# A hybrid decoder layer on eight cores: trailing sums of the pool group taken before the u projection, and hi and lo products of the first FFN in turn

## The chip, the cores and the metric

One Trainium2 chip; the program runs on 8 cores at once. Each core computes 64 of the 512 tokens and reads all weights for itself; nothing passes between cores. The time is that of the slowest core in device microseconds. Before the change the median of 3 runs is 273.23 us (272.88 to 273.28).

## The reference

Everything is float32. Cut to what matters here (D_MODEL 1024, D_FF 2816, windows 2, 4, 8, 16; four pool groups of 128 channels):

```python
h = rms_norm(x, ffn1_norm);  x = x + 0.5 * swiglu(h, ffn1_w_gate, ffn1_w_up, ffn1_w_down)
h = rms_norm(x, mix_norm);   z = h @ w_in          # [u 512 | q 512 | k 128 | v 128]
pool_y = causal_pool_mixer(u, pool_w, pool_scale)
attn_y = sliding_window_sink_attention(rms_norm(q), rms_norm(k), v, sinks)   # window 128
x = x + concat[rms_norm(pool_y), rms_norm(attn_y)] @ w_out
h = rms_norm(x, ffn2_norm);  x = x + 0.5 * swiglu(h, ffn2_w_gate, ffn2_w_up, ffn2_w_down)
x = x + sigmoid(rms_norm(x, ple_norm) @ w_ple_gate) * (p @ w_ple_proj)

def causal_pool_mixer(u, pool_w, pool_scale):
    for g, win in enumerate((2, 4, 8, 16)):
        c = jnp.cumsum(ug, axis=1)
        count = jnp.minimum(pos + 1, win)
        d = (c - c_shifted_by_win) / count - ug     # trailing mean minus token
    y = einsum('bsgc,gcd->bsgd', d, pool_w) * pool_scale
```

The trailing mean is linear in u, and u is linear in h. So it may be taken of u after the projection, or of h before it.

## The kernel before

**Tokens.** A core holds 192 tokens transposed (`x_t`, channels on partitions): 128 of the halo and its own 64. FFN 1 runs on all 192, since the attention and the pool windows look back; everything behind the mix runs on the own 64.

**Weights.** They come as a stream of 160 chunks of 128x1024 float32 (512 KB), in the order of their use, on SyncE's queue (L352), into a ring of 45 slots: 34 of its own, 8 in the space of FFN 1's activations, and 3 (`HI_LATE`) in the space of the rounded weights `hi` once FFN 1 is over. `slot_plan` lays them out, and a load waits on `w_used`, the count of chunks that TensorE is done with.

**FFN 1 (chunks 0 to 65).** Weights and activations are split into a rounded part and a rest, `hi` and `lo`, in fp32r. ScalarE makes `hi` of a chunk (L398), VectorE `lo` (L584). For each block of 128x128 weights TensorE runs a hi product (`hi_product`, 384 columns: hi and lo of the activations) and a lo product (`lo_product`, 192 columns). `gate_up` takes blocks two at a time: hi, hi, lo, lo. The down projection does the same for the two blocks `kk` of each output. The first three chunks go in passes: 8 hi products, then 8 lo products.

**The mix.** TensorE's order is written out by hand. First `own_tokens`: for each k of 8 the q projection of the own tokens on one half of the array's columns (64 wide, 512 columns stream), k and v on the other half (256 columns), and four products of the p projection on the half of k and v. Behind k = 5 stand four matmuls of one column that sum squares over partitions (`mix_stat`), for three token ranges: halo, `LATER` (tokens 64 to 191), own. ScalarE makes reciprocal roots of them (`rstd_nat`). Then k and v of the halo (`KV_BANK`), then `project_u(k)`: the 128 tokens of LATER as stationary operand, 512 columns, 8 matmuls, placed between the turns of q and k (L795), the mask and the scores (L942, L951). ScalarE scales and stores u (`u_f`, L497), and four matmuls with `bands` (L984), a matrix of 1/count less the unit, give d, turned, at once; ScalarE stores it as `d_t`, and `pool_w` follows (L994).

float32 matmuls of this stage (L873, `tile`) take two passes each in the trace: a row x8 is 4 matmuls.

VectorE in the mix: sums of squares of q and k (L653, L655), their scaling (L658 to L662), the same for the halo's k (L665 to L668), the query matrix (L673), the softmax (L682 to L695). ScalarE stands between: reciprocal roots (L404, L405), k turned (`k_t`, L484), exponentials (L492).

**FFN 2 and the last gate** are float32, own tokens stationary on both column halves (`both`).

## Time and profile before

| | |
|---|---|
| median of 3 runs | 273.23 us |
| profiled execution | 273.26 us; span of its slowest core (core 1) 271.4 us, so 1.9 us lie around the span |
| spans of all cores | 268.2 to 271.4 us |
| TensorE busy | 262.3 us, 97% of the span |
| VectorE, ScalarE busy | 143.8 us, 127.6 us |
| transfers | 85.93 MB; the queue of weights is busy in 94.5% of the span |
| chain that ended last | TensorE 88% of the span, transfers 5% (at the start), VectorE 3% |

A busy TensorE here may be one whose matmuls still drain; how fast it goes is read from the distance of starts. A stage is read by who waits for whom at its end: in FFN 1 and FFN 2 TensorE starts without a gap, in the mix it waits now and then for VectorE or ScalarE.

### The profile page before, as it was taken

Reading aid. Unit: us, or ns where it says so; the run is one execution under the profiler, and the core shown is the slowest. Engines: PE = TensorE matmul, PEld = TensorE weight load, DVE = VectorE, ACT = ScalarE, POOL = GpSimd, SP = SyncE. Lnnn points to the kernel's source line nnn. Section 1 sums busy time; section 2 is a strip of 40 time slices with the busy share of each in tenths; the row PEclk is TensorE's granted clock in tenths of the full one; section 3 lists DMA queues with packets and bytes.
Section 4 is the critical chain, followed back from the end, with each engine's and each line's share of the span. In section 5 each row is a group of like instructions: output and inputs, shape, how many; then the busy total and the mean of one; then the engine's idle time right before and its main releaser. Section 6 shows DMA issues by size and latency. Waiting matters only on the chain.

```text
span 271.4 us, 4415 instructions; the slowest of 8 cores (268.2 to 271.4 us)
## 1 busy us (share of the span) xinstructions
PE 262.3 (97%) x1811; PEld 215.5 (79%) x1811; DVE 143.8 (53%) x240; ACT 127.6 (47%) x224; POOL 2.8 (1%) x11
## 2 busy tenths in 40 slices
PE   8888999999999999999999999999999999999992
PEld 8888999999999999999999995667433334666672
DVE  2778998988898989885555344362320101000012
ACT  4858776776767676684444133644202010300031
POOL 0000000000000000000000020000000000000000
PEclk9999999999999999999999999999999999999998
DMA  6989999999999999999999999999999999999921
GB/s 155 324 301 346 330 339 332 348 343 330 343 332 334 328 339 332 342 326 343 330 336 344 349 334 333 328 335 339 327 345 333 336 343 337 336 337 328 318 86 39
DMA packets 14899, 85.93 MB, mean 317 GB/s; under 512 B 1696, under 2 KB 2080, under 8 KB 6816
## 3 DMA queue, kind: packets, MB, share of 16 engines
q1 hardware_dynamic: 14880, 85.66, 94.5%
q8 instruction: 14, 0.23, 0.3%
q14 instruction: 5, 0.04, 0.1%
HBM read 85.39 MB, written 0.26 MB: 316 GB/s over the span
## 4 chain that ended last, share of the span: by engine, by line
PE 88%; DMA 5%; DVE 3%; ACT 1%; SPq 1%; issue 0%; DVEq 0%
PE bank L786 33%; PE bank L873 33%; PE bank L791 18%; DMA twice<-in_weights 5%; PE bank L795 2%; DVE lo L584 1%; SPq L352 1%; PE bank L975 1%; PE bank L951 0%; ACT hi L398 0%; DVE gate_up L610 0%; DVE gate_up L615 0%; PE bank L994 0%; PE bank L989 0%; PE bank L984 0%
## 5 line engine op out<-in xcount | busy, mean ns | idle before, releaser
L786 PE MATMUL bank<-h,hi 128*128 128x384 f32 x352 | 93.1, 350 | 2.9 <-DVE lo L584 1.2
L584 DVE TENSOR_TENSOR lo<-twice,hi 128x1024 fp32r<-128x1024 f32 x66 | 80.3, 1222 | 17.8 <-ACT hi L398 17.4
L398 ACT ACTIVATE hi<-twice 128x1024 fp32r<-128x1024 f32 x65 | 68.1, 1052 | 19.4 <-PE bank L791 16.0
L791 PEld LDWEIGHTS bank<-h,lo 128*128 128x128 f32 x352 | 62.5, 188 | 0.0
L791 PE MATMUL bank<-h,lo 128*128 128x192 f32 x352 | 62.3, 262 | 0.0
L786 PEld LDWEIGHTS bank<-h,hi 128*128 128x128 f32 x352 | 53.8, 192 | 3.7 <-ACT hi L414 1.3
L873 PE MATMUL bank<-twice,h_f 128*64 128x512 f32 (+5 forms) x278 | 53.1, 475 | 0.0
L786 PE MATMUL bank<-act,hi 128*128 128x384 f32 x176 | 47.3, 350 | 0.0
L873 PEld LDWEIGHTS bank<-twice,h_f 128*64 128x64 f32 (+1 forms) x278 | 24.5, 143 | 20.7 <-issue 18.1
L791 PEld LDWEIGHTS bank<-act,lo 128*128 128x128 f32 x176 | 31.9, 188 | 0.0
L791 PE MATMUL bank<-act,lo 128*128 128x192 f32 x176 | 31.8, 262 | 0.0
L786 PEld LDWEIGHTS bank<-act,hi 128*128 128x128 f32 x176 | 26.7, 192 | 0.0
L758 DVE SCALAR_TENSOR_TENSOR act_nat<-bank,stat,gate_s 128x512 f32<-128x512 f32 (+1 forms) x3 | 2.1, 706 | 33.7 <-PE bank L873 33.7
L427 ACT ACTIVATE part_lo<-bank 128x384 f32<-128x384 f32 x22 | 10.7, 485 | 13.3 <-PE bank L791 13.3
L610 DVE TENSOR_TENSOR gate_up<-bank,part_lo 128x384 f32<-128x384 f32 x22 | 12.2, 555 | 5.8 <-ACT part_lo L427 5.8
L873 PE MATMUL bank<-twice,act 128*64 128x256 f32 x128 | 14.9, 380 | 0.0
L615 DVE TENSOR_TENSOR gate_up<-gate_up,rstd 128x384 f32<-128x384 f32 x22 | 12.3, 558 | 3.5 <-DVE gate_up L610 0.6
L873 PE MATMUL bank<-raw,h_f 128*64 128x512 f32 (+3 forms) x90 | 13.9, 433 | 0.0
L434 ACT ACTIVATE silu<-gate_up 128x192 f32<-128x192 f32 x22 | 8.0, 364 | 10.7 <-DVE gate_up L615 10.7
L873 PEld LDWEIGHTS bank<-twice,act 128*64 128x64 f32 x128 | 9.1, 137 | 4.6 <-issue 0.2
L550 ACT ACTIVATE gate_s<-bank,stat 128x512 f32<-128x512 f32 (+1 forms) x3 | 2.0, 652 | 21.2 <-PE bank L873 21.2
L873 PEld LDWEIGHTS bank<-raw,h_f 128*64 128x64 f32 x90 | 5.9, 137 | 6.2 <-issue 5.6
(139 smaller groups left out, 162.2 us busy)
## 6 DMA issues: line engine op xcount, KB each, us to landing
twice<-in_weights SPq DMA_DIRECT2D x63, 1024.0 KB, 25.4
raw<-in_weights SPq DMA_DIRECT2D x22, 512.0 KB, 18.3
twice<-in_weights SPq DMA_DIRECT2D x12, 512.0 KB, 14.5
consts<-in_consts SPq DMA_DIRECT2D x1, 672.0 KB, 34.2
table_x<-in_x SPq DMA_DIRECT2D x1, 412.0 KB, 3.7
table_x<-in_x SPq DMA_DIRECT2D x1, 384.0 KB, 5.5
out<-x_nat SPq DMA_DIRECT2D x2, 64.0 KB, 2.0
out<-x_nat SPq DMA_DIRECT2D x4, 32.0 KB, 2.0
```

Source lines behind the costliest of these rows:

```text
L352: sp.dma_start(dst, src).then_inc(raw_loaded[SIGNAL[c]], 16)
L398: nc.scalar.activation(hi_slot(c)[:], raw[SLOT[c]], ACT.Copy).then_inc(w_hi_act, 1)
L427: nc.scalar.activation(part_lo[:], psum[:, 2 * b:2 * b + 2, TOK:2 * TOK], ACT.Copy).then_inc(gu_copied, 1)
L434: nc.scalar.activation(silu[:], gate_up[:, 0, :], ACT.Silu).then_inc(silu_done, 1)
L584: nc.vector.tensor_tensor(lo[SLOT[c]][:], raw[SLOT[c]], f32(hi_slot(c)[:]), ALU.subtract)\
L610: link(nc.vector.tensor_tensor(gate_up[:], psum[:, 2 * b:2 * b + 2, 0:TOK], part_lo[:], ALU.add))
L615: nc.vector.tensor_tensor(gate_up[:], gate_up[:], rstd1[:].unsqueeze(1).broadcast_to([P, 2, TOK]), ALU.mult).then_inc(gu_scaled, 1)
L786: return nc.tensor.matmul(dst[:, 0:2 * TOK], parts(c, col, P)[0], x.rearrange("p a t -> p (a t)"), start=first, stop=last)
L791: return nc.tensor.matmul(dst[:, 0:TOK], parts(c, col, P)[1], x[:, 0, :], start=False, stop=last)
L795: return nc.tensor.transpose(dst, src, ident[rows, rows])
L873: return nc.tensor.matmul(dst, x, raw[SLOT[c]][:, col:col + n], start=first, stop=last)
L975: ins = nc.tensor.matmul(pv[rows, :], v_f[0:keys, n, rows], p[:, two, rows], start=n == 0, stop=n == 1)
```

## The change

Two edits of order and one of method:

- FFN 1: `gate_up` and the down projection issue hi and lo of one block in turn (`weights_stationary`). The down projection, but for its last chunk of each half, also goes over `kk` outside and outputs inside. The first three chunks stay in passes.
- The pool group: `near_x` is h of the 16 tokens ahead of the own ones and the own 64, scaled by their rstd; `window[g]` are its sums over 2, 4, 8, 16 tokens by doubling (five VectorE operations over all 8 k), and `finish_window(g)` scales the first 16 tokens by win/count (a new constant of 64 columns, where `bands` had 256), divides by win and takes the token off. u is then projected from the 64 finished tokens of each group: `project_u(pair, k)`, 64-wide stationary operands on both column halves, 128 columns. `bands` goes; two turns take its place.
- With it the sums of squares move from behind k = 5 to behind k = 2 of `own_tokens`; the LATER one goes, and one of 80 columns over all partitions comes; ScalarE makes `rstd_near` first. `HI_LATE` falls from 3 to 2 (the windows need the room).

The core of the diff:

```diff
-ACT_SLOTS, HI_LATE = 8, 3
+ACT_SLOTS, HI_LATE = 8, 2
...
+            rsqrt(rstd_near[:], bank[STAT_BANK][:, 8:8 + NEAR + OWN], D).then_inc(near_rstd, 1)
+            rsqrt(rstd_nat, bank[STAT_BANK][:, 0:2], D).then_inc(mix_rstd, 1)
...
-            nc.scalar.activation(u_f[:], bank[U_BANK], ACT.Copy, scale=rstd_nat[:, 1:2]).then_inc(u_ready, 1)
+            nc.scalar.activation(d_rows[:], bank[U_BANK][:, 0:2 * P], ACT.Copy).then_inc(u_ready, 1)
...
+            dve.wait_ge(near_rstd, 1)
+            link(nc.vector.tensor_tensor(near_x[:], h_f[:, :, P - NEAR:TOK],
+                                         rstd_near[:].unsqueeze(1).broadcast_to([P, KD, NEAR + OWN]), ALU.mult))
+            last, back = near_x[:], 1
+            for g in range(G):
+                length = last.shape[2]
+                link(nc.vector.tensor_tensor(window[g][:], last[:, :, length - widths[g]:length],
+                                             last[:, :, length - widths[g] - back:length - back], ALU.add))
+                last, back = window[g][:], 2 * back
...
+            def finish_window(g):
+                own = window[g][:, :, widths[g] - OWN:widths[g]]
+                link(nc.vector.tensor_tensor(own[:, :, 0:NEAR], own[:, :, 0:NEAR],
+                                             start_scale[:, g, :].unsqueeze(1).broadcast_to([P, KD, NEAR]), ALU.mult))
+                nc.vector.scalar_tensor_tensor(own, own, 1.0 / POOL_WINDOWS[g], near_x[:, :, NEAR:NEAR + OWN],
+                                               ALU.mult, ALU.subtract).then_inc(window_ready, 1)
...
-                for first in range(0, KD, 2):
-                    for k in (first, first + 1):
-                        hi_product(bank[c % 4], c, k * P, h[:, k], k == 0)
-                    for k in (first, first + 1):
-                        ins = lo_product(bank[c % 4], c, k * P, h[:, k], k == KD - 1)
+                    ins = weights_stationary(bank[c % 4], c, k * P, h[:, k], k == 0, k == KD - 1, part)
...
-                for i in range(HALF):
-                    for kk in range(2):
-                        hi_product(out_bank(i), c, kk * COLS + i * P, act1[:, 2 * j + kk], j == 0 and kk == 0)
-                    for kk in range(2):
-                        ins = lo_product(out_bank(i), c, kk * COLS + i * P, act1[:, 2 * j + kk], last and kk == 1)
+                order = [(kk, i) for kk in range(2) for i in range(HALF)]
+                for kk, i in order:
+                    ins = weights_stationary(bank[HALF * (1 - half) + i], c, kk * COLS + i * P, act1[:, 2 * j + kk],
...
-                    if k == HALF + 1:
+                    if k == 2:
...
-            def project_u(k):
-                ins = tile(bank[U_BANK], h_f[:, k, LATER], c, k % 2 * COLS, COLS, k == 0, k == KD - 1)
+            def project_u(pair, k):
+                pe.wait_ge(window_ready, 2 * pair + 2)
+                for side in range(2):
+                    g = 2 * pair + side
+                    ins = tile(bank[U_BANK][side_rows(side), pair * P:(pair + 1) * P], window[g][:, k, widths[g] - OWN:widths[g]],
+                               c, k % 2 * COLS + g * P, P, k == 0, k == KD - 1)
```

How instructions move, at three places. TensorE, a chunk of the down projection (`act` the activations, `hi` and `lo` the weights), before:

```order
L786 MATMUL bank<-act_138,hi_130 128x384 [waits act_ready,w_lo_dve]
L786 MATMUL bank<-act_138,hi_130 128x384
L791 MATMUL bank<-act_138,lo_100 128x192 x2
L786 MATMUL bank<-act_138,hi_130 128x384 x2
L791 MATMUL bank<-act_138,lo_100 128x192 x2
```

and now:

```order
L822 MATMUL bank<-act_136,hi_128 128x384 [waits act_ready,w_lo_dve]
L824 MATMUL bank<-act_136,lo_100 128x192
L822 MATMUL bank<-act_136,hi_128 128x384
L824 MATMUL bank<-act_136,lo_100 128x192
L822 MATMUL bank<-act_136,hi_128 128x384
```

The number of products is the same; runs of two have become runs of one.

TensorE in the mix, from k = 5 of the own tokens to the scores, before:

```order
L873 MATMUL bank<-twice_54,consts 64x512 [waits x1_ready,raw_loaded0]
L910 MATMUL bank<-ones,sq_sum 128x1 [waits acc_ready]
L910 MATMUL bank<-ones,sq_sum 128x1
L910 MATMUL bank<-ones,sq_sum 64x1 x2
...
L873 MATMUL bank<-twice_56,h_f 128x256 x8
L873 MATMUL bank<-twice_57,h_f 128x512 [waits raw_loaded6]
L795 MATMUL bank<-consts,k_f 128x64 [waits proj_kept,q_normed,k_normed]
```

and now, from k = 2:

```order
L890 MATMUL bank<-twice_70,h_f 64x512 [waits hm_ready,raw_loaded32]
L890 MATMUL bank<-twice_56,h_f 64x256
L927 MATMUL bank<-ones,sq_sum 128x1 [waits acc_ready]
L927 MATMUL bank<-ones,sq_sum 64x1 x2
L928 MATMUL bank<-sq_sum,ones 128x80
...
L890 MATMUL bank<-twice_56,h_f 128x256 x8
L890 MATMUL bank<-twice_57,window_152 64x128 [waits window_ready,raw_loaded6]
L890 MATMUL bank<-twice_57,window_153 64x128
L890 MATMUL bank<-twice_57,window_152 64x128 [waits window_ready,raw_loaded6]
L890 MATMUL bank<-twice_57,window_153 64x128
L829 MATMUL bank<-consts,k_f 128x64 [waits proj_kept,q_normed,k_normed]
```

The sums of squares stand three k earlier, and each u matmul of 512 columns has become two pairs of 128, of which the second pair of groups comes later.

VectorE now, between the last sum of squares and the softmax (the rows without `near_x` or `window` are those of before):

```order
L664 TENSOR_TENSOR near_x<-h_f,rstd_near 128x640 [waits near_rstd,hm_ready]
L669 TENSOR_TENSOR window_152<-near_x 128x624 [waits dve_chain]
...
L669 TENSOR_TENSOR window_155<-window_154 128x512 [waits dve_chain]
L676 TENSOR_TENSOR window_152<-window_152,consts 128x8x16 [waits dve_chain]
L678 SCALAR_TENSOR_TENSOR window_152<-window_152,near_x 128x8x64 [waits dve_chain]
L683 TENSOR_REDUCE stat<-q_sq 64x8 [waits own_squared]
L685 TENSOR_REDUCE stat<-k_sq 64x2 [waits own_squared]
L676 TENSOR_TENSOR window_153<-window_153,consts 128x8x16
L678 SCALAR_TENSOR_TENSOR window_153<-window_153,near_x 128x8x64 [waits dve_chain]
L689 TENSOR_SCALAR stat<-stat 128x8 [waits own_rstd]
...
L704 TENSOR_SCALAR q_diag<-bank,table_x 64x4x64 [waits memsets,q_turned]
L676 TENSOR_TENSOR window_154<-window_154,consts 128x8x16
```

Five window operations stand ahead of the sums of q, and the four finishing pairs lie between the steps of q, k and the softmax.

## Rows read from the trace of the kernel before

**Rows 1.** Cores: span and granted TensorE clock of each.

```profile
core 1: 271.4 us, clock 0.996
...
core 5: 269.8 us, clock 0.999
```

**Rows 2.** Chain that ended last, core 1, FFN 1 and mix: start us, us, what.

```profile
27.45 0.38 PE bank L786 x2
...
112.88 0.38 PE bank L786 x2
...
179.82 5.15 PE bank L873 x12
```

**Rows 3.** Timeline, weight loads of core 1, one cycle of FFN 1: start, us, what.

```profile
60.17 0.19 PEld L791 LDWEIGHTS bank<-h,lo 128*128 128x128 f32 x1
...
60.45 0.19 PEld L786 LDWEIGHTS bank<-h,hi 128*128 128x128 f32 x1
...
60.75 0.19 PEld L791 LDWEIGHTS bank<-h,lo 128*128 128x128 f32 x1
```

**Rows 4.** The same view, the passes of eight at the start.

```profile
11.77 1.36 PEld L786 LDWEIGHTS bank<-h,hi 128*128 128x128 f32 x8
...
14.06 1.36 PEld L786 LDWEIGHTS bank<-h,hi 128*128 128x128 f32 x8
```

**Rows 5.** The same view, core 1, the mix.

```profile
166.47 0.14 PEld L873 LDWEIGHTS bank<-twice,h_f 128*64 128x64 f32 x1
...
169.15 0.73 PEld L910 LDWEIGHTS bank<-ones,sq_sum 128*128 128x128 f32 x8 [0.81 <-issue]
...
171.67 3.75 PEld L873 LDWEIGHTS bank<-twice,h_f 128*128 128x128 f32 x18 [0.81 <-issue]
176.18 0.14 PEld L795 LDWEIGHTS bank<-consts,k_f 64*128 64x128 f32 x1 [0.76 <-issue]
...
177.33 0.14 PEld L795 LDWEIGHTS bank<-consts,k_f 128*128 128x128 f32 x1 [0.22 <-DVE k_f L668]
...
178.17 1.35 PEld L951 LDWEIGHTS bank<-k_t,q_diag 128*128 128x128 f32 x8 [0.48 <-ACT k_t L484]
...
184.81 0.80 PEld L795 LDWEIGHTS bank<-consts,s 128*128 128x128 f32 x7 [0.32 <-issue]
185.74 0.97 PEld L984 LDWEIGHTS bank<-consts,u_f 128*128 128x128 f32 x8
186.78 0.85 PEld L989 LDWEIGHTS bank<-consts,table_x 128*64 128x64 f32 x16
```

**Rows 6.** The same view, core 1, the end.

```profile
260.45 1.73 PEld L873 LDWEIGHTS bank<-raw,h_f 128*64 128x64 f32 x32 [0.17 <-issue]
...
262.66 3.45 PEld L873 LDWEIGHTS bank<-twice,h_f 128*64 128x64 f32 x48
```

**Rows 7.** Timeline, VectorE of core 1, the mix.

```profile
164.86 1.53 DVE L646 TENSOR_TENSOR sq_sum<-sq_sum,x_sq 128x192 f32<-128x192 f32 x4
172.56 0.68 DVE L653 TENSOR_REDUCE stat<-q_sq 64x8 f32<-64x512 f32 x1 [6.17 <-ACT q_sq L462]
...
179.27 0.56 DVE L682 TENSOR_REDUCE stat<-bank 128x2 f32<-128x384 f32 x1 [1.48 <-PE bank L951]
...
182.47 0.56 DVE L695 TENSOR_TENSOR s<-s,stat 128x384 f32<-128x384 f32 x1
```

**Rows 8.** Groups of instructions by form, VectorE: busy us, mean ns.

```profile
L584 DVE TENSOR_TENSOR lo<-twice,hi 128x1024 fp32r<-128x1024 f32 x66 | 80.3, 1222 | 17.8 <-ACT hi L398 17.4 <-ACT hi L414 0.2
...
L771 DVE TENSOR_TENSOR x_nat<-x_nat,open_s 128x128 f32<-128x128 f32 x2 | 0.6, 291 | 0.1
```

**Rows 9.** Last weight loads, core 5: the queue's instructions, then TensorE's timeline.

```profile
L352 SPq DMA_DIRECT2D twice<-in_weights x3: 1721/1980/6239, 236.4 to 244.4; - x3
...
DMA to landing us min/median/max: 19.1/19.6/24.7
...
260.97 3.45 PEld L873 LDWEIGHTS bank<-twice,h_f 128*64 128x64 f32 x48
```

More of the change, by code:

```diff
@@ L207, in layer @@
         d_t = at("d_t", [P, G, OWN], rest_at)
-        u_f = at("u_f", [P, COLS], hi_at)
+        near_x = at("near_x", [P, KD, NEAR + OWN], h_at + 6144)
+        rstd_near = at("rstd_near", [P, NEAR + OWN], h_at + 8704)
+        widths = [NEAR + OWN - win for win in POOL_WINDOWS]
+        window_at = (hi_at + 4096, hi_at + 4096 + 4 * KD * widths[0], hi_at + 4096 + 4 * KD * (widths[0] + widths[1]), hi_at)
+        window = [at(f"window{g}", [P, KD, widths[g]], window_at[g]) for g in range(G)]
+        d_rows = at("d_rows", [P, 2 * P], hi_at + 2048)
         q_sq = at("q_sq", [P, NQ, HD], hi_at + 2048)
@@ L782, in parts, with weights_stationary @@
                 return hi_slot(c)[:, first:first + n], lo[SLOT[c]][:, first:first + n]
-            def hi_product(dst, c, col, x, first, last=False):
-                return nc.tensor.matmul(dst[:, 0:2 * TOK], parts(c, col, P)[0], x.rearrange("p a t -> p (a t)"),
-                                        start=first, stop=last)
-            def lo_product(dst, c, col, x, last):
-                return nc.tensor.matmul(dst[:, 0:TOK], parts(c, col, P)[1], x[:, 0, :], start=False, stop=last)
+            def weights_stationary(dst, c, col, x, first, last, part=None):
+                w = parts(c, col, P)
+                if part != 1:
+                    ins = nc.tensor.matmul(dst[:, 0:2 * TOK], w[0], x.rearrange("p a t -> p (a t)"), start=first, stop=False)
+                if part != 0:
+                    ins = nc.tensor.matmul(dst[:, 0:TOK], w[1], x[:, 0, :], start=False, stop=last)
+                return ins
             def turn(dst, src, first=0):
@@ L804, in _, with gate_up_pass @@
             keep_warm(WARM_UP)
-            def gate_up_hi(c):
+            def gate_up_pass(c, part=None):
                 for k in range(KD):
-                    if c == 0:
+                    if c == 0 and part == 0:
                         if k % HALF == 0:
@@ L855, in _ @@
                     pe.wait_ge(gu_taken, NF)
-                def out_bank(i):
-                    return bank[HALF * (1 - half) + i]
-                for i in range(HALF):
-                    for kk in range(2):
-                        hi_product(out_bank(i), c, kk * COLS + i * P, act1[:, 2 * j + kk], j == 0 and kk == 0)
-                    for kk in range(2):
-                        ins = lo_product(out_bank(i), c, kk * COLS + i * P, act1[:, 2 * j + kk], last and kk == 1)
-                    if last and i < HALF - 1:
+                order = [(kk, i) for kk in range(2) for i in range(HALF)]
+                if last:
+                    order = [(kk, i) for i in range(HALF) for kk in range(2)]
+                for kk, i in order:
+                    ins = weights_stationary(bank[HALF * (1 - half) + i], c, kk * COLS + i * P, act1[:, 2 * j + kk],
+                                             j == 0 and kk == 0, last and kk == 1)
+                    if last and kk == 1 and i < HALF - 1:
                         ins.then_inc(down_part, 1)
@@ L954, in _ @@
                     ins.then_inc(scored, 1)
-            for k in range(2, KD):
-                project_u(k)
+            for k in range(HALF, KD):
+                project_u(0, k)
+            for k in range(KD):
+                project_u(1, k)
             def turn_probs(i):
@@ L982, in _ @@
             pe.wait_ge(proj_kept, 2)
-            for g in range(G):
-                ins = nc.tensor.matmul(bank[D_BANK][:, g * OWN:(g + 1) * OWN], u_f[:, g * P:(g + 1) * P], bands[:, g, :],
-                                       start=True, stop=True)
+            for pair in range(2):
+                cols = slice(pair * P, (pair + 1) * P)
+                ins = turn(bank[D_BANK][:, cols], d_rows[:, cols])
             ins.then_inc(d_done, 1)
@@ L1181, in position_constants @@
     mask = np.where(seen, 0.0, NEG).astype(np.float32)
-    near = back[:, OWN:]
-    bands = np.zeros((P, G, OWN), np.float32)
-    for g, win in enumerate(POOL_WINDOWS):
-        inside = (near >= 0) & (near < win) & (key[OWN:] >= 0)[None, :]
-        count = np.minimum(query + 1, win).astype(np.float32)
-        mean = np.where(inside, np.float32(1.0) / count[:, None], np.float32(0.0))
-        bands[:, g, :] = (mean - (near == 0)).T
-    return np.concatenate([mask, mask]), bands
+    start_scale = [win / np.minimum(query[0:NEAR] + 1, win).astype(np.float32) for win in POOL_WINDOWS]
+    return np.concatenate([mask, mask]), np.tile(np.concatenate(start_scale).astype(np.float32), (P, 1))
 def local_tokens(core):
@@ L1215 @@
         own_p = a["p"][0, 0, core * OWN:(core + 1) * OWN]
-        mask, bands = position_constants(core)
+        mask, start_scale = position_constants(core)
         maps.append({
@@ L1221 @@
             "in_consts": np.concatenate([
-                mask, bands.reshape(P, -1), eye, np.roll(eye, OWN, 1) + eye,
+                mask, start_scale, eye, np.roll(eye, OWN, 1) + eye,
                 a["pool_w"][0].transpose(1, 0, 2).reshape(P, -1), own_p.reshape(OWN, 2, P).transpose(2, 1, 0).reshape(P, -1)], 1),
```

64 lines of the change are left out of this document (34 added, 30 removed).

## The prediction, made before the change ran

> **What bounds the kernel now.** I read the cores first [rows 1]: core 1 is the slowest with 271.4 us, at full clock, and core 5 stands 1.6 us below it. Then the chain of waits [rows 2]: in FFN 1 nothing but TensorE. A group of four products (hi, hi, lo, lo) starts every (112.88 - 27.45) / 149 = 0.5734 us, without a gap. So half of the span is TensorE's pace with those products, and VectorE and ScalarE, which make hi and lo, are ahead of it. In the mix the chain is still mostly TensorE's: the last six u matmuls are 12 passes in 5.15 us, 0.43 each [rows 2]. But here two short waits show for VectorE (turn of k) and ScalarE (scores) [rows 5]: the chain q, k, softmax runs beside u and is nearly as long. Its end, at 182.47 + 0.56 = 183.03 [rows 7], lies 1.8 us ahead of the second batch of turns of the probabilities at about 184.8 [rows 5]. That 1.8 us is all the slack behind which VectorE could take more work. Behind the mix TensorE goes on without waits until its last weight load at 262.66 + 3.45 [rows 6], so what the mix gains arrives at the end, as long as the weights are there. On core 5 they only just are: its last load goes out at 244.4 and lands 19.1 us later, at 263.5, and its last chunk is first loaded into the array at 260.97 + 3.45 - 0.86 = 263.56 [rows 9]. Core 5 is bound by both.
>
> **FFN 1, hi and lo in turn.** The number of products stays. 528 pairs exist (352 and 176 hi products), 24 of them in the passes of eight, which stay: 504 pairs change order. A pair costs 0.2867 us now. Starts of weight loads tell what a product costs in its place [rows 3]: the lo half of a group (60.17 to 60.45) takes 0.28, the hi half (60.45 to 60.75) 0.29 to 0.30, which with the sum of 0.5734 is 0.282 and 0.2915. Each half is one long gap (a hi product streams, about 0.175 to 0.18) and one short gap (a weight load that a lo product is too short to cover, about 0.11). In turn, every pair has one of each as well. The nearest rows bound a pair: as the lo half, 0.282, or as the hi half, 0.2915. Over 504 pairs that is -2.4 to +2.4 us. The passes of eight say that run length matters little: 16 products in 14.06 - 11.77 = 2.29 us [rows 4], and four groups take 4 x 0.5734 = 2.294. I take a value a little above the middle, 0.288 (+0.0015 a pair), since each hi product now comes right behind a lo product, as the first one of the hi half does, where the longer gap is: **+0.75 us**.
>
> **u and bands.** Removed from TensorE: 16 u passes of 0.43, 6.9 us, and `bands`, 186.78 - 185.74 = 1.04 us [rows 2, 5]. Added: 32 matmuls of 128 columns on the two column halves, 64 loads. The last gate has this very form: 32 loads in 1.74 us [rows 6], so 3.5 us. Two turns at 0.11 (seven in 0.80 [rows 5]) are 0.22. TensorE's work falls by 4.2 us. That is the most the mix could give; the chain beside it decides how much.
>
> **Sums of squares.** (1) They now stand ahead of the load at 166.47 [rows 5], where k = 3 begins. The last addition of squares ends at 164.86 + 1.53 = 166.39 [rows 7], so the wait costs nothing, but by 0.1 us only. (2) Up to k = 2 the half with q has 6 passes (2.58 us), the one with k, v and p 2.15; up to k = 5 they were even. The group uses the whole array, so the halves meet there, and the 0.43 is lost. (3) The group: one 128-wide column pair goes, an 80-column one comes (both two loads of 0.11), and the array goes from 64 to 128 wide and back once more. The group with its restart takes about 0.65 us and waits 0.8 at its head in the row, mostly the last q pass [rows 5]; for the second change of width I take 0.3 (between 0, if nothing drains, and 0.65, the whole group again). So q, k and v are done **0.73 us later**.
>
> The Trainium skill, TensorEngine Tiling (Array Packing), Key Properties, says that a change of tiling mode drains the engine. By that rule the 0.3 stands, and the u matmuls add more changes, which fall into waits below; without it the mix would come out 0.3 better. The 0.81 idle ahead of the group agrees in kind.
>
> **VectorE's chain.** float32 operations cost 0.156 us + 1.04 ns an element, from 128 and 1024 elements at 0.291 and 1.222 us [rows 8]. `near_x` and four windows (640, 624, 608, 576, 512 elements, each linked, +0.03) are 4.0 us; a finishing pair is 0.32 + 0.69, less some 0.08 of overlap, 0.92. The sums end at about 167.6 on TensorE, ScalarE needs 0.65, so the chain starts at 168.3, windows end at 172.3, the first pair at 173.2. The sum of q's squares was at 172.56 [rows 7], now 173.29: just covered. The second pair fits into ScalarE's root of q (delay of q's scaling 0.2 more, covered by the u matmuls). k of the halo, turned at 177.33 [rows 5], comes at 178.06. Now the third and fourth pair, 1.84 us, stand between the query matrix (end 178.5) and the softmax: it starts at 180.3 instead of 179.27 [rows 7], **+1.03 us**, and ends at 184.06. TensorE, done with scores and u at 183.0, waits for it, turns the second batch until 184.5, and d until 184.75. The turns of x, at 186.78 before [rows 5], start at 184.78: **-2.0 us** for the mix. `d_t` and the copies on ScalarE fit beside these turns.
>
> All transfers: one slot of 45 less is 512 KB less in flight, against 19 us from issue to landing [rows 9]: nothing. 96 KB of constants less bring every landing about 0.3 us forward.
>
> **Sum.** -2.0 + 0.75 = -1.25 us on core 1, a span of 270.15. Core 5 stays at about 269.8 - 0.3 = 269.5, by its weights. The profiled execution took 273.26, 1.9 more than its span, and stands 0.03 above the median of the runs. Forecast **272.0 us**.
>
> **Rivals.**
> (A) TensorE gains more, and the transfers end it. For it: if pairs go like the lo half, -2.4 more. Core 1 then falls to what the weights allow, core 5's 269.5: 271.4, taken as 271.3. Against it: no load starts ahead of the product before it in rows 3, so nothing is averaged over two products. Chance 0.15.
> The Trainium skill, TensorE: Matmul & The Clock Gate, section on the steps of a matmul, says that weight loads are pulled ahead of matmuls in flight. Were that more than one deep, alternation would spread the long and short gaps; it would end at the same 271.3, and is in A's chance.
> (B) VectorE carries more of the chain: each finishing pair and the windows at 20% over my price (7.7 us of added work, +1.5) with no cover. The mix gives 0.7, the order takes 0.75: 273.2, no change. For it: the cover is tight at 173.2 and at 166.4. Chance 0.18.
> (C) Slower: each pair costs as the hi half, 0.2915 [rows 3], +2.4 us over 504 pairs, and the mix gives 1.6: 274.1. It decides from 0.291 a pair on; below, the mix pays for it. For it: all hi products then follow a lo product. Against: the lo loads follow hi products, as in the cheaper half, and rows 4. Chance 0.12.
> (D) The u edit moves nothing, since the softmax is late by as much as u is shorter: 273.9 with the order's cost. Chance 0.05.
>
> **Numbers.** The forecast has 0.50 (271.5 to 272.7). About 0.2%, 0.55 us, is what a measurement of this kernel can tell from none. Faster: 0.46 of the forecast's, A's 0.15 and a little of B, 0.63. Same: B and the forecast's edge, 0.20. Slower: C, D, a rest of B, 0.17. The range leaves out A's end and half of C: 271.2 to 273.9.
>
> **What would show it.** Right: FFN 1's groups of four products start every 0.576 us (0.574 to 0.579); 32 u matmuls in 3.5 us; the softmax's first reduction 1 us later than before, counted from the end of FFN 1; TensorE waits for VectorE ahead of the turns of the probabilities; turns of x 2 us earlier, again from the end of FFN 1; core 1 or another near 270, and last chunks used as they land. Wrong: a pair under 0.285 or over 0.29; a stall at the sums of squares; windows longer than 4.3 us; waits for transfers of over 1 us in FFN 2.

## The result and the profile after

Two executions of the changed kernel took 270.69 and 271.31 us, where the kernel before, on the same chip, took 272.88 to 273.28: a ratio of 0.9924, 95% interval 0.9899 to 0.9949. That is faster, as forecast, but by 2.1 us, not 1.25, and at 271.0 it lies 0.2 us under the range. Executions in which some cores ran at a lower granted clock (some 15 us and more slower) are left out of every time, count and ratio here.

The cores of the changed kernel (span from first to last instruction, mean granted clock) answer to [rows 1]:

```profile
core 1: 267.3 us, clock 0.998
...
core 5: 268.7 us, clock 0.996
core 6: 268.9 us, clock 0.999
core 7: 268.8 us, clock 0.998
```

Core 1 fell by 4.1 us, core 5 by 1.1; cores 0, 2, 3 and 4 lie at 267.3 to 267.9.

A hi product with the lo product of the same block is called a pair here, and the time from pair to pair the pace of a core. In FFN 1, the timeline of core 1's weight loads (start, duration) answers to [rows 3]:

```profile
59.96 0.19 PEld L822 LDWEIGHTS bank<-h,hi 128*128 128x128 f32 x1
60.07 0.19 PEld L824 LDWEIGHTS bank<-h,lo 128*128 128x128 f32 x1
...
60.82 0.19 PEld L822 LDWEIGHTS bank<-h,hi 128*128 128x128 f32 x1
```

Three pairs in 60.82 - 59.96 = 0.86: about 0.286 each at this resolution. Many pairs tell it better. The same view at the end of FFN 1 and in the mix, core 1:

```profile
154.97 0.19 PEld L822 LDWEIGHTS bank<-act,hi 128*128 128x128 f32 x1
...
160.94 0.19 PEld L822 LDWEIGHTS bank<-act,hi 128*128 128x128 f32 x1
161.05 0.19 PEld L824 LDWEIGHTS bank<-act,lo 128*128 128x128 f32 x1
...
164.12 0.51 PEld L927 LDWEIGHTS bank<-ones,sq_sum 128*128 128x128 f32 x6 [0.80 <-DVE sq_sum L656]
...
169.91 0.19 PEld L890 LDWEIGHTS bank<-twice,h_f 128*128 128x128 f32 x1 [0.81 <-issue]
...
175.85 0.42 PEld L890 LDWEIGHTS bank<-twice,window 128*64 128x64 f32 x8
176.43 1.27 PEld L976 LDWEIGHTS bank<-k_t,q_diag 128*128 128x128 f32 x8 [0.17 <-ACT k_t L494]
177.93 2.60 PEld L890 LDWEIGHTS bank<-twice,window 128*64 128x64 f32 x48 [0.23 <-issue]
181.03 0.39 PEld L829 LDWEIGHTS bank<-consts,s 128*64 128x64 f32 x4 [0.50 <-issue]
181.87 0.39 PEld L829 LDWEIGHTS bank<-consts,s 128*64 128x64 f32 x4 [0.44 <-DVE s L728]
...
182.64 0.85 PEld L1016 LDWEIGHTS bank<-consts,table_x 128*64 128x64 f32 x16 [0.17 <-issue]
```

From 154.97 to 160.94 are 21 pairs: (160.94 - 154.97) / 21 = 0.2843 each, not 0.288 and not the 0.2867 of before. All eight cores have it. The last load of FFN 1 starts at 161.05. In the kernel before it is the second of the group that starts at 163.37 (163.37 + 0.18 = 163.55):

```profile
163.37 0.36 PEld L791 LDWEIGHTS bank<-act,lo 128*128 128x128 f32 x2
```

So FFN 1 is 2.5 us shorter on core 1. 1.2 of it is the pace; the rest is early stalls of core 1 in the run before, which cores beside it didn't have. From those two loads the mix is counted, up to the turns of x (the loads of `table_x`), which stand near its end: they stood 186.78 - 163.55 = 23.23 behind [rows 5], and now stand 182.64 - 161.05 = 21.59 behind. The mix gives **1.64 us**, not 2.0. Its chain ends as forecast, in VectorE: TensorE waits ahead of each batch of turns of the probabilities (0.50 and 0.44, the second one put down to `s`). VectorE's timeline, core 1, answers to [rows 7]:

```profile
165.86 0.83 DVE L664 TENSOR_TENSOR near_x<-h_f,rstd_near 128x640 f32<-128x640 f32 x1 [1.91 <-ACT rstd_near L414]
166.72 0.81 DVE L669 TENSOR_TENSOR window<-near_x 128x624 f32<-128x624 f32 x1
167.57 2.31 DVE L669 TENSOR_TENSOR window<-window 128x608 f32<-128x608 f32 x3
169.91 0.29 DVE L676 TENSOR_TENSOR window<-window,consts 128x128 f32<-128x128 f32 x1
...
174.98 0.23 DVE L698 TENSOR_SCALAR stat<-stat 128x2 f32<-128x2 f32 x1 [0.60 <-ACT stat L414]
...
176.09 0.29 DVE L676 TENSOR_TENSOR window<-window,consts 128x128 f32<-128x128 f32 x1
...
178.06 0.56 DVE L715 TENSOR_REDUCE stat<-bank 128x2 f32<-128x384 f32 x1
```

Windows: 169.91 - 165.86 = 4.05 us (forecast 4.0). Finishing pairs three and four: 178.06 - 176.09 = 1.97 (1.84). The softmax's first reduction stands 178.06 - 161.05 = 17.01 behind FFN 1, where it stood 179.27 - 163.55 = 15.72: 1.29 later (1.03).

At the end the transfers are the bound. Last weight loads of core 5, the changed kernel, answering to [rows 9]:

```profile
259.51 0.66 PEld L890 LDWEIGHTS bank<-twice,h_f 128*64 128x64 f32 x8 [0.99 <-issue]
260.74 0.63 PEld L890 LDWEIGHTS bank<-twice,h_f 128*64 128x64 f32 x8 [0.57 <-DMA twice<-in_weights]
261.98 0.85 PEld L890 LDWEIGHTS bank<-twice,h_f 128*64 128x64 f32 x16 [0.61 <-DMA twice<-in_weights]
263.22 0.85 PEld L890 LDWEIGHTS bank<-twice,h_f 128*64 128x64 f32 x16 [0.39 <-DMA twice<-in_weights]
```

Each of the last three chunks is waited for. By the landing of its transfer in the trace, the last one is there at 263.18 and is loaded 0.04 us later. On cores 2 to 7 it is used within 0.07 us of its landing; only cores 0 and 1 have it 0.2 us or more before they need it.

### The profile page after: what moved, and what is told of

It reads as the page before. It is cut to its first block, busy times and chain, and to the rows that moved or that the text cites. A ratio compares the mean times of both kernels' runs of the same rounds, so it can differ in the third digit from the quotient of the medians.

```text
span 268.8 us, 4531 instructions; the slowest of 8 cores (267.3 to 268.9 us)
## 1 busy us (share of the span) xinstructions
PE 258.8 (96%) x1853; PEld 213.2 (79%) x1853; DVE 151.3 (56%) x253; ACT 127.5 (47%) x226; POOL 2.9 (1%) x11
## 3 DMA queue, kind: packets, MB, share of 16 engines
q1 hardware_dynamic: 14880, 85.56, 95.1%
## 4 chain that ended last, share of the span: by engine, by line
PE 77%; DMA 10%; DVE 9%; ACT 1%; issue 1%; SPq 0%; DVEq 0%
PE bank L822 35%; PE bank L890 22%; PE bank L824 16%; DMA twice<-in_weights 10%; DVE lo L594 3%; PE bank L829 1%; DVE window L669 1%; PE bank L976 1%; PE bank L1002 1%; DVE window L678 1%; ACT hi L407 0%; DVE stat L715 0%; DVE gate_up L620 0%; DVE gate_up L625 0%; PE bank L1021 0%
## 5 line engine op out<-in xcount | busy, mean ns | idle before, releaser
L822 PE MATMUL bank<-h,hi 128*128 128x384 f32 x352 | 98.5, 359 | 2.6 <-ACT hi L423 2.3
L824 PE MATMUL bank<-h,lo 128*128 128x192 f32 x352 | 85.2, 252 | 0.0
L822 PEld LDWEIGHTS bank<-h,hi 128*128 128x128 f32 x352 | 65.7, 188 | 3.3 <-ACT hi L423 2.5
L824 PEld LDWEIGHTS bank<-h,lo 128*128 128x128 f32 x352 | 65.7, 191 | 0.0
L822 PE MATMUL bank<-act,hi 128*128 128x384 f32 x176 | 50.1, 359 | 0.0
L890 PE MATMUL bank<-twice,h_f 128*64 128x512 f32 (+4 forms) x292 | 49.0, 450 | 1.0 <-DMA twice<-in_weights 0.6
L824 PE MATMUL bank<-act,lo 128*128 128x192 f32 x176 | 44.1, 250 | 0.0
L890 PEld LDWEIGHTS bank<-twice,h_f 128*64 128x64 f32 (+1 forms) x292 | 22.4, 140 | 22.2 <-issue 18.3
L822 PEld LDWEIGHTS bank<-act,hi 128*128 128x128 f32 x176 | 33.1, 188 | 0.0
L890 PE MATMUL bank<-raw,h_f 128*64 128x512 f32 (+2 forms) x60 | 12.3, 509 | 0.0
```

What stands on the lines that cost most here:

```text
L822: ins = nc.tensor.matmul(dst[:, 0:2 * TOK], w[0], x.rearrange("p a t -> p (a t)"), start=first, stop=False)
L824: ins = nc.tensor.matmul(dst[:, 0:TOK], w[1], x[:, 0, :], start=False, stop=last)
L890: return nc.tensor.matmul(dst, x, raw[SLOT[c]][:, col:col + n], start=first, stop=last)
```

## The experiments

Chips differ: e1 to e4 ran on one chip, e5 to e8 on a second, e9 to e11 on a third, e12 to e14 on a fourth. Ratios are to the kernel before on the same chip.

**e1_order_only.** The kernel before with hi and lo of a block in turn, and nothing else. (The down products keep outputs outside and `kk` inside, where the changed kernel has it the other way round.)

```diff
-                for first in range(0, KD, 2):
-                    for k in (first, first + 1):
-                        hi_product(bank[c % 4], c, k * P, h[:, k], k == 0)
-                    for k in (first, first + 1):
-                        ins = lo_product(bank[c % 4], c, k * P, h[:, k], k == KD - 1)
+                for k in range(KD):
+                    hi_product(bank[c % 4], c, k * P, h[:, k], k == 0)
+                    ins = lo_product(bank[c % 4], c, k * P, h[:, k], k == KD - 1)
```

(and the same in the down products)

> Theory: in turn, a pair of hi and lo costs 0.2844 us (176 + 108 ns between starts) in place of 0.2867, so FFN 1 is 504 x 0.0023 = 1.2 us shorter on the cores that had 0.2867 (six of eight), and the slowest core, one of these, gains it: 272.0 us, ratio 0.996. Rival: the pair's gain is taken back at the end by the weights, which land no earlier: 272.7 or more, ratio 0.999 and up. Rival of my forecast (order costs 0.75): 273.8, ratio 1.003.

Measured: ratio 1.0024 [1.0007, 1.0041], a little slower, where I expected 0.996. The third figure of the expectation (1.003, the order costs) is near, but not for its reason. Five cores have 0.2844 a pair and end at 269.0 to 271.0; cores 2, 5 and 7 have 0.290 and end at 272.4, 271.5 and 271.7. The order doesn't have one price. It has two, and the time is that of the slowest of eight cores.

**e2_u_only.** The changed kernel with FFN 1 as before (hi, hi, lo, lo).

```diff
-                gate_up_pass(c)
+                for first in range(0, KD, 2):
+                    for part in range(2):
+                        for k in range(first, first + 2):
+                            ins = weights_stationary(bank[c % 4], c, k * P, h[:, k], k == 0, k == KD - 1, part)
+                ins.then_inc(w_used, 1)
```

(and the same in the down products)

> Theory: the turns of x start 21.6 us after the last product of FFN 1 in place of 23.2, so TensorE gains 1.6 us whatever the order in FFN 1; pairs stay at 0.2867 on most cores. The slowest core ends at 271.5 to 271.9, ratio 0.994 to 0.996. Rival: most of the 2.1 us came from the order; then this one is over 272.5 (ratio over 0.998).

It has no ratio. Its trace shows the turns of x 21.53 us behind FFN 1 on cores 3 to 7 (granted clock 0.995 to 0.999), and that of e1 shows them at 23.30: the mix's gain is the u edit's, whole.

**e3_late2.** The kernel before with one slot less for weights in flight.

```diff
-ACT_SLOTS, HI_LATE = 8, 3
+ACT_SLOTS, HI_LATE = 8, 2
```

> Kernel before with 44 slots in place of 45, nothing else. Theory: about 19 us of transfers are in flight, one slot is 1.5 us of them, so the last landing and the time stay: ratio 1.000 within 0.002. Rival: the slot is missed at the end, last chunks land up to 1.5 us later: ratio up to 1.005.

One execution, 272.54 us, no ratio. The mix stands as before (turns of x at 23.23). No cost shows, but a single run excludes only one of more than about 1 us.

**e4_stat_k3.** The changed kernel, its group of sums of squares one step later (`if k == 3`, was `if k == 2`).

> The changed kernel with the sums of squares behind k = 3 in place of k = 2, where both halves of the array are even. Theory: the stage of q, k and v ends 0.43 us earlier (8.43 us after FFN 1 in place of 8.86), but the window sums start some 0.5 to 0.8 later; they have no cover (the sum of q's squares already waits for them), so q's scaling and all behind comes 0.4 to 0.8 later and the turns of x go from 21.59 to 22.0 to 22.4. Rival: the windows have room, and the turns of x come 0.43 earlier, 21.2. The time: within 0.3 us of the changed kernel either way, since the weights bound the end.

Measured, on cores 0, 1, 2, 4 and 7: the halo's k and v at 8.44 us behind FFN 1 where the changed kernel has 8.86, 0.42 sooner, since the halves are even there. But the turns of q come 0.87 later (13.96 against 13.09), and turns of x 0.88 later (22.47 against 21.59). Ratio to the kernel before 0.9997 [0.9958, 1.0035]. So VectorE's chain starts from this group, has no cover, and passes every delay of it on to the end of the mix. The ratio says less about this edit than it seems to. Cores 0, 1 and 3 had the pace of 0.290. And on cores 3, 5 and 6 the granted clock fell in the mix (0.71 on core 3 from 180 to 190 us, 0.84 on core 5 and 0.91 on core 6 from 170 to 180), and the turns of x came at 24.81, 23.25 and 23.33. Core 3 was the slowest, 273.4 us.

**e5_u_only_again.** The kernel of e2 once more.

> The same kernel as e2 (u from window sums, FFN 1 in hi, hi, lo, lo), since e2 gave no undisturbed time. Theory: every core rolls one of two paces of FFN 1 at its last stall, around 26 us. In hi, hi, lo, lo they are 0.2867 and 0.2834 us a pair, and with eight cores the slowest nearly always has 0.2867; the mix gives 1.6 us; the time is 271.0 to 271.8, ratio 0.992 to 0.996, with little spread. Rival: the window sums give nothing at the end, ratio 0.998 and up.

Measured: eight runs, 270.51 to 271.59 us, median 271.1; ratio 0.9923 [0.9895, 0.9952]. The u edit alone gives what the whole change gave.

**e6_after_again.** The changed kernel on the same chip as e5.

> The changed kernel again. Theory: in turn the two paces are 0.2844 and 0.2901 us a pair. A run in which all eight cores roll the faster is 270.7 to 271.3, one with a core at the slower is 1.7 us of TensorE above u_only, 272.5 to 273.1. So the undisturbed runs fall in two groups, their mean ratio is 0.995 to 1.000, and e5 is faster than this one by 0.5 us or more. Rival: the first ratio (0.9924) is the kernel's, all undisturbed runs are 270.7 to 271.3.

Measured: twelve runs, 270.23 to 273.02 us, median 271.64; ratio 0.9938 [0.9913, 0.9963]. That is under the 0.995 that I had as the least. Its median is 0.5 us above that of e5, but the intervals overlap: which of the two is faster is not shown. How many weight loads a core issues in the 100 us from 40 to 140 is the pace, and one view shows it for all cores (columns: window, length, busy and count, granted clock, DMA share, GB/s); cores 1 and 2 of the profiled run, in that order:

```profile
40.00:140.00 100.00, 100.00 (x705) 1.00 1.00 338
...
40.00:140.00 100.00, 100.00 (x691) 1.00 1.00 337
```

705 loads are 200 / 705 = 0.284 a pair, 691 are 0.289; six cores have the first, and cores 2 and 6 the second. The clock is full on all of them in these 100 us. Cores 2 and 6 end FFN 1 at 163.6 and 163.8, core 0, which had an early stall, at 162.3, the others at 160.8 to 161.2, and their spans are 270.0 and 270.2, where cores 1, 5 and 7 have 267.3 to 267.8. (0.2901 - 0.2844) x 504 = 2.9 us fits. The slowest core of this run is neither of them, though. It is core 3, with 270.6 us: it has the short pace and waits for its last chunk, which lands at 264.67.

```profile
264.71 0.85 PEld L890 LDWEIGHTS bank<-twice,h_f 128*64 128x64 f32 x16 [0.40 <-DMA twice<-in_weights]
```

So the pace alone doesn't tell the time of a run; the landing of the last chunk differs by more than 4 us between the cores of this one (260.5 to 264.7). Over the seven profiled runs with hi and lo in turn (the first one, e1, e4, e6, e8, e10, e13) 11 of 56 cores had the long pace.

**e7_runs4.** The changed kernel with four hi products, then four lo.

> The changed kernel with runs of four (four hi, four lo) in FFN 1. Theory: the first passes of eight give gaps of 108, 111, 111, 112 for lo and 180, 176, 181, 174 for hi, so a pair of the slower pace is 0.288; if the two paces are a matter of phase, there are two again, some 3 to 6 ns apart. Rival: longer runs are free of it, all eight cores show one pace.

One execution, 272.64 us. All eight cores issue 694 or 695 loads in the same 100 us: 0.288 a pair, one pace, where I expected two again. The length of a run does matter, against what the prediction read from [rows 4].

**e8_less_bytes.** The changed kernel, where the first eight chunks of FFN 2's down products load half of their columns.

```diff
+                if C_DOWN2 <= c < C_DOWN2 + 8:
+                    half = n * CHUNK // 2
+                    dst, src = dst[:, 0:half], src[:, 0:half]
```

> The changed kernel, but the loads of eight chunks of the second down projection bring only half their columns, 2 MB or some 6 us of the stream less (the other half is what lay there; so part of the weights is wrong). Theory: the last cores end as their weights land. Without that bound a core with the faster pace ends where TensorE does: the slowest core of such a run at about 267.3 in place of 268.9, the time 269.3 in place of 270.7; a run with a core at the slower pace stays at about 272.7. Rival: transfers are not what ends it, the time stays at 270.7 to 271.

Measured: ten runs, ratio 0.9943 [0.9914, 0.9972]. Two took 269.7 and 269.8, with no core above 268.0; the other eight took 271.4 to 272.1, with one core or more at 269.7 to 270.3. In the one that has a trace (271.4), the core at 269.7 is the one at 0.290, and all others are at 0.2844; that the other seven are alike is judged by the spans. The twelve runs of e6 fall apart in the same way: four without a core above 269.1 took 270.2 to 270.9, the other eight 271.3 to 273.0 (median 271.9, against 271.8 here). So with every core at the short pace the transfers cost the changed kernel 0.5 to 1 us. With one core at the long pace they cost next to nothing in the median, though single runs, as the traced one of e6, are still ended by them.

**e9_late_stalls.** Short stalls put into FFN 1, to ask when a core's pace is set. `LATE_STALLS` names chunks 24, 38 and 52, but the edited line serves the gate and up products alone, chunks 3 to 43. So the stall at 52 never came, and each core has two.

```diff
-                    pe.wait_ge(gu_taken, c // 2 - 1)
+                    pe.wait_ge(gu_taken, c // 2 - (c not in LATE_STALLS))
```

> The changed kernel, but ahead of chunks 24, 38 and 52 of FFN 1 TensorE waits until the pair of chunks that it has just made is taken out of PSUM (elsewhere it waits for the pair before that one). So each core gets three short stalls in the middle of FFN 1. Theory (each stall draws the core's pace anew): of 40 cores seen so far with hi and lo in turn, 9 had 0.290 us a pair and 31 had 0.2844, each from the last early stall to the end of FFN 1. Drawn anew 24 times, with 9 in 40 for the slower one, a core's pace should change at about 24 x 2 x 0.225 x 0.775 = 8 of the 24 stalls; at least 3. Rival (the pace belongs to the core for the whole execution): no change at any of the 24. Either way the span grows by the three waits, 1 to 3 us each.

Measured: the trace has the two stalls, at 67 and 101 us, on every core, and none later. That makes 16 cases, not 24, for which the sum of the expectation gives 5 or 6 changes. In 15 of the 16 the pace behind the stall was the short one. Core 1, then core 2, weight loads in three stretches; each of the first two has a stall near its end (the 1.5 us that the busy time falls short of the length):

```profile
30.00:70.00 40.00, 38.54 (x272) 1.00 1.00 326
75.00:105.00 30.00, 28.53 (x198) 1.00 1.00 334
110.00:150.00 40.00, 40.00 (x283) 1.00 0.99 333
```

```profile
30.00:70.00 40.00, 38.54 (x272) 1.00 1.00 333
75.00:105.00 30.00, 28.54 (x202) 1.00 1.00 335
110.00:150.00 40.00, 40.00 (x283) 1.00 0.99 333
```

Core 1 has 198 loads where core 2 has 202: the long pace between the first stall and the second, and the short one again behind that. Its second stall:

```profile
101.88 0.19 PEld L823 LDWEIGHTS bank<-h,hi 128*128 128x128 f32 x1 [1.47 <-DVEq L622]
```

So the pace doesn't belong to the core; a stall can change it either way. Two changes are fewer than the 3 I wanted at least, and this run alone doesn't show draws anew. The traces of the seven other runs with hi and lo in turn show more. Most of their cores stall once more near 24.5 us, with 24 pairs ahead of that stall and 480 behind it. Core 0 of the first measurement:

```profile
17.14 0.19 PEld L822 LDWEIGHTS bank<-h,hi 128*128 128x128 f32 x1 [0.21 <-DVE lo L594]
...
23.81 0.19 PEld L822 LDWEIGHTS bank<-h,hi 128*128 128x128 f32 x1
...
24.64 0.19 PEld L822 LDWEIGHTS bank<-h,hi 128*128 128x128 f32 x1 [0.53 <-issue]
```

Ahead of it (23.81 - 17.14) / 23 = 0.290, behind it 0.2844 to the end of FFN 1. There are 44 cores with one clean pace on either side. Of 24 that had 0.290 ahead of the stall, 6 had it behind; of 20 that had 0.2844, 4 had 0.290 behind. The pace behind the stall hardly depends on the one ahead of it (6 of 24 against 4 of 20), and on none of the 56 cores did it change in the 480 pairs. Why a stall ends in one or the other stays open.

**e10_no_finish.** The changed kernel without `finish_window(2)` and `finish_window(3)`.

> The changed kernel without the third and the fourth finishing pair (the windows of 8 and 16 tokens stay unscaled sums, without the token's own value taken off), 1.97 us of VectorE's work between the query matrix and the softmax (176.09 to 178.06 in the changed kernel's trace). Theory (this work is what delays the softmax, and the softmax's end is what the turns of x wait for): the first reduction comes when the scores are there, 0.9 us sooner, and the turns of x start 0.7 to 0.9 us sooner, 20.7 to 20.9 us after FFN 1's last weight load, where the changed kernel has 21.59. Rival (TensorE's own work, the u matmuls and scores, already ends the mix there): under 0.2 us sooner.

Core 0, last loads of FFN 1 (ending at 161.76), then the mix's end:

```profile
161.76 0.19 PEld L823 LDWEIGHTS bank<-act,lo 128*128 128x128 f32 x1
...
178.64 2.60 PEld L889 LDWEIGHTS bank<-twice,window 128*64 128x64 f32 x48 [0.23 <-issue]
181.41 0.39 PEld L828 LDWEIGHTS bank<-consts,s 128*64 128x64 f32 x4 [0.17 <-issue]
181.97 0.39 PEld L828 LDWEIGHTS bank<-consts,s 128*64 128x64 f32 x4 [0.16 <-DVE s L727]
...
182.74 0.85 PEld L1015 LDWEIGHTS bank<-consts,table_x 128*64 128x64 f32 x16 [0.17 <-issue]
```

Turns of x at 182.74 - 161.76 = 20.98, 0.61 us sooner. The waits ahead of the turns fell from 0.50 and 0.44 to 0.17 and 0.16, and TensorE, with the u matmuls, ends the mix. The theory's direction holds, and its size is a little under the 0.7 that I had as the least: of 1.97 us of VectorE's work only 0.61 was uncovered.

**e11_scale_split.** The kernel of e5, the scalings of windows 3 and 4 moved into VectorE's wait for the root (the `[0.60 <-ACT stat L414]` above).

```diff
             nc.vector.tensor_reduce(k_stat, k_sq[:, 0:NKV, :], axis=AXIS_X, op=ALU.add).then_inc(kh_summed, 1)
+            scale_start(2)
+            link(scale_start(3))
```

> The version with the u edit alone (hi, hi, lo, lo in FFN 1), and in it the scaling of the first 16 tokens of the third and the fourth window stands behind the sum of the halo k's squares, where VectorE otherwise idles 0.6 us for the root. Theory (VectorE's order ends the mix, and idle time in it can be filled): the softmax's first reduction 0.6 us sooner, turns of x at 20.9 to 21.1 us after FFN 1's last weight load instead of 21.53, median of the runs 270.3 to 270.7 us, where the u edit alone had 271.1. Rival (the idle time is needed: the halo's k comes later by as much, 0.3 us or more, and its turn with it): turns of x at 21.3 or later, median 271 or more. Cores that TensorE does not bound at the end (a last chunk used as it lands, span about 268.8 in the changed kernel) would hold the median at 270.6 even if the mix gives all of it.

Measured: turns of x at 20.98 to 21.02, 0.52 us sooner, as expected. The time didn't follow: ratio 0.9993 [0.9958, 1.0028], seven runs of 273.56 us and more where I expected a median of 270.3 to 270.7. The last chunk is used 0.04 us behind its landing on cores 0 to 5, whose clock is full, and so it is on the slowest core of e9 and on that of e10. On this chip the transfers ended these three kernels. That led to the last three runs.

**e12_u_only_third, e13_after_third, e14_scale_split_again.** The kernels of e5, e6 and e11 on one chip.

> The u edit alone, FFN 1 in hi, hi, lo, lo, once more, on the chip of the next two. If TensorE ends it (as on the earlier chip where this version had 271.1 us): ratio to the kernel before 0.992 to 0.995, and last chunks of most cores used with a lead of over 0.2 us on their landing. If the transfers end it: ratio 0.996 to 1.000, every core's last four chunks used within 0.05 us of landing.

> The changed kernel once more, beside e12. Theory (each core has one of two paces in FFN 1, 0.2844 or 0.290 a pair, against 0.2867 or 0.2833 for hi, hi, lo, lo): where TensorE ends it, its median lies 0.2 to 0.8 us above that of e12 and its runs spread wider, since one core or more of eight mostly has 0.290; the best runs lie at or under e12's best. Where transfers end it, the two are within 0.3 us. Rival (the order in turn is the better one on a new chip, as the first measurement of 270.7 and 271.3 suggested): at least 0.3 us under e12.

> The u edit alone with the third and fourth window's scaling moved into VectorE's idle time, its mix 0.52 us shorter in the trace (turns of x at 21.0 instead of 21.53). Where TensorE ends the kernel, its median is 0.3 to 0.6 us under e12's; where the transfers end it, within 0.2 us of e12's. Either way the turns of x stand at 20.98 to 21.03 us behind the last weight load of FFN 1.

Measured: ratios 1.0011 [0.9989, 1.0032], 0.9997 [0.9969, 1.0024] and 0.9986 [0.9960, 1.0012]; medians 274.8, 274.2 and 274.2, the kernel before 274.6. No version shows a gain there. The medians of e13 and e14 lie 0.6 us under that of e12, which is more than the 0.3 and 0.2 that I expected where transfers end it, and for e13 the sign of the rival; but all three intervals overlap, so nothing is decided by it. In the traces, all eight cores of e13 had the short pace, and it didn't help. Core 5 of e12, last weight loads:

```profile
261.60 0.85 PEld L897 LDWEIGHTS bank<-twice,h_f 128*64 128x64 f32 x16 [0.67 <-DMA twice<-in_weights]
262.83 0.85 PEld L897 LDWEIGHTS bank<-twice,h_f 128*64 128x64 f32 x16 [0.38 <-DMA twice<-in_weights]
...
266.63 0.85 PEld L897 LDWEIGHTS bank<-twice,h_f 128*64 128x64 f32 x16 [0.64 <-DMA twice<-in_weights]
267.87 0.85 PEld L897 LDWEIGHTS bank<-twice,h_f 128*64 128x64 f32 x16 [0.39 <-DMA twice<-in_weights]
```

The last chunk is used at 267.87, 4.65 us later than on core 5 of the changed kernel above (263.22), though TensorE's 100 us in FFN 1 hold the same 699 loads as in e5. In all three kernels every one of the eight cores uses its last chunk within 0.05 us of landing. The stream itself is slower. The stretches 40 to 140 and 185 to 245 (last two columns: DMA share, GB/s), first core 5 of the changed kernel in its first run, then core 5 of e12:

```profile
40.00:140.00 100.00, 100.00 (x705) 100.00 (x705) 81.53 (x116) 66.07 (x97) 0.00 (x0) 1.00 1.00 335
185.00:245.00 60.00, 60.00 (x395) 28.70 (x393) 7.17 (x18) 9.61 (x22) 0.00 (x0) 1.00 1.00 339
```

```profile
40.00:140.00 100.00, 100.00 (x700) 100.00 (x699) 81.69 (x115) 65.94 (x98) 0.00 (x0) 1.00 1.00 332
185.00:245.00 60.00, 60.00 (x399) 28.99 (x395) 6.94 (x17) 10.35 (x24) 0.00 (x0) 1.00 1.00 334
```

The DMA engines are busy all the time in both, and move 1 to 1.5% less here. The profile's page gives 85.56 MB for the queue; at 337 GB/s (the mean of 335 and 339) that is 253.9 us, at 333 it is 256.9. So 3.0 of the 4.65 us are the rate in these stretches; the rest I can't place. The kernel before has no trace from this chip, so that transfers end it there as well is not shown: it is concluded from its 274.6 us, where on the first chip, with TensorE at its end, it took 273.1.

## Why the prediction was right and wrong

- **FFN 1, pair of products.** This is the step that failed first. I took one price, 0.288, "a little above the middle", for +0.75 us. There are two: 0.2844, on four cores of five, and 0.290. I had both ends in the bounds, 0.282 and 0.2915, but as ways in which the chip might work, not as two states of it in one run. In the first measurement all eight cores had 0.2844: -1.2 us where I had +0.75. The 0.288 was right on no core; it turned up only in runs of four (e7). It also was in reach: in the kernel before, cores 3 and 7 had 708 and 707 loads in the 100 us where the others had 699, and I read the pace from core 1 alone.
- **Bound.** Right that core 1 was TensorE's. Wrong that core 5 was "bound by both", and this is the second step that failed: "core 5 stays at about 269.8 - 0.3 = 269.5, by its weights". [Rows 9] show its last 48 loads in one run without a wait, so its 269.8 was TensorE's end. The core that did wait in the kernel before was core 7, span 268.2 us:

```profile
262.67 0.85 PEld L873 LDWEIGHTS bank<-twice,h_f 128*64 128x64 f32 x16 [0.38 <-DMA twice<-in_weights]
```

Its span ends 5.5 us behind that load; that of core 5, which had not waited, 6.2 behind its last chunk's first load. In e12 to e14, where every core waits, it is 5.4 to 5.8. Core 5's landing at 263.5, less the 0.3 forecast, plus 5.5 would have given a floor of 268.7. Cores 5 to 7 measured 268.7 to 268.9, and their last chunk landed at 263.1 to 263.2, 0.3 earlier, as forecast. With the floor at 269.5, the true price of a pair alone would have led to 271.4, within the range; it took both errors to miss it. And the pace of the stream, which I took as fixed, moves this floor by several us from chip to chip (e12).
- **Rival A** (TensorE gains more, transfers end it, 271.3) is what the first run shows: a pair under 0.285, which I had named as a sign of being wrong, and cores 5 to 7 waiting for weights. I priced it by my floor, so it stood 0.3 us too high. The range was meant to leave it out, but its lower bound of 271.2 took it in by 0.1. **Rival C** (a pair near 0.2915, slower) is the same mechanism on its other side: e1 shows it, 0.290 on three cores and a ratio of 1.0024. With the u edit beside it, the whole change is still faster than the kernel before (e6).
- **Reason against A**, that no load starts ahead of the product before it: it doesn't forbid the short pace. At either pace the gap from a hi load to its lo load is 0.108; the gap from there to the next hi load is itself 0.176 or 0.182 (means from 40 to 140 us, core 1 of the first run and core 2 of e6). Nothing had to be averaged over two products.
- **Sums of squares.** Forecast 0.73 us later for q, k and v, measured 0.74 (halo's k and v at 8.86, were at 171.67 - 163.55 = 8.12). That the wait would cost nothing was right by little: the row names `sq_sum` for the 0.80 ahead of the group, as long as the idle time ahead of it before [rows 5]. The split into 0.43 for the uneven halves and 0.3 for the second change of width is borne out by e4, where evening them out gave 0.42.
- The Trainium skill, TensorEngine Tiling (Array Packing), Key Properties, says that a change of tiling mode drains the engine. The trace agrees in kind: the u matmuls behind the scores wait 0.23 us at their head, and the turns behind those 0.17 at best (e10).
- **VectorE's chain.** Right as the mechanism, and in its windows (4.05). Off in size: the late finishing pairs took 1.97, not 1.84 (they don't overlap as I had it), and the first reduction came 1.29 later, not 1.03. Then TensorE had 0.5 us of waits and restarts where I let the turns follow each other. Together 0.36 us of the 2.0. e10 shows that these pairs cost 0.61, e11 that half a microsecond comes back from VectorE's own idle time.
- **Sum.** -1.64 for the mix and -1.2 for the order on core 1 give -2.8; early stalls that core 1 had in the run before, and that the sum left out, make it -4.1; and the transfers leave 2.1 of it, on the last cores. What the change is worth by the medians: on the chip of e5 to e8, 1.7 us for the u edit alone and 1.2 for the whole; that the order in turn costs the difference is not clear of noise. On the chip of e12 to e14 no gain shows.
- **Chances.** "Faster" came true in two of the three measurements of the changed kernel, the first and e6, and "same" in the third (e13). The first alone would have told that both parts help; that reading doesn't stand. All eight cores at the short pace was luck of that run: 11 of 56 cores had the long one.

The version to keep is the u edit alone with the scalings moved (e14): it doesn't depend on which of the two paces in turn a core gets, and its mix is 0.6 us shorter than that of the changed kernel. That it is faster in time is not shown.

## What to carry to other kernels

Read the pace of a long stretch on every core, by counting instructions in one window, before you price an edit to it: the time is that of the slowest core, and one core's pace may be one of two. Before you shorten a compute chain, look at how far ahead of its use the last transfer lands on each core; where a core uses its data 0.04 us behind the landing, the gain ends there, and a stream slower by 1% can take all of it. A landing close to the use is not yet a bound: look for the wait in the row. When an engine has idle time inside a dependent chain, split an added piece of work so that its independent half fits into that wait (e11: 0.52 us).

## What the runs showed of the hardware that I had not expected

- TensorE's alternation of a product of 384 columns and one of 192, with a weight load each, has two stable paces at full clock: 0.2844 or 0.290 a pair in turn, 0.2867 or 0.2833 in runs of two, one of 0.288 in runs of four (one execution, eight cores). The pace is set anew at a stall (long on 10 of 44 cores behind the stall near 24.5 us, whatever it was before), and then holds for over 100 us.
- A core that waits for its last chunk can end sooner behind it than one that doesn't: 5.4 to 5.8 us behind the chunk's first load in e12 to e14, where all cores wait, and 6.2 to 6.4 on the eight cores of e8, where none does. Why is not shown.
- With all DMA engines busy for 100 us (share 1.00), a core moved 335 to 339 GB/s in the changed kernel's first run, and 332 to 335 on the chip of e12 and e13. On a kernel that needs its last bytes as they land, that is more than the whole change was worth.
